# One decoder step: splits, rounding and reloads moved at four seams of a tuned kernel

### What does this kernel compute?

```
def layer_end(x, gate, y, w_out, g_post):
    return x + gate * rms_norm(y @ w_out, g_post)

def short_conv_mixer(h, conv_buf, w_in, w_conv, w_out):
    b_g, c_g, v, z = jnp.split(h @ w_in, 4, axis=-1)
    ...
    y = b_g * conv * jax.nn.silu(z)
    return y @ w_out, padded[:, -(CONV_WIDTH - 1):]

def shared_latent_kv(x, pos, g_in, w_down, g_latent):
    ckv, kpe = jnp.split(rms_norm(x, g_in) @ w_down, [KV_LORA_RANK], axis=-1)
    return rms_norm(ckv, g_latent), rope(kpe, pos)

def mla_output(o_lat, z, w_kv_up, w_out):
    o = jnp.einsum('bthc,chv->bthv', o_lat, w_kv_up[..., QK_NOPE_DIM:]).reshape(b, t, D_ATTN)
    return (o * jax.nn.silu(z)) @ w_out
```

### What does the change do?

- Second output projection: the high and low parts of the first feature half are split as soon as their rows are final; the first token half needs no sample, the second needs heads 0 to 7. The split of the second token half stands between the gates of sample heads. TensorE waits for the last head only ahead of the second weight chunk. Tiles are moved in the memory so that nothing is overwritten (`wv_ring`, `q_lat`, `q_rope_sample`, `wk2`).
- First output projection: the splits stand sooner in the last convolution unit. In both projections the first block difference (`mix_first`) is made ahead of the rest, and the second remainder of the differences one product sooner.
- Both norms: a root of one column is taken ahead of the last squares; the token columns of the second half are summed first; the reciprocal is spread by transposes.
- Norm between the layers: tiles 0 to 7 and x's third group come back ahead of weight chunks W_KV and W_KV + 1; those chunks' remainders move from GpSimd to VectorE; the first tile is scaled from PSUM; rounding stands ahead of the square.

```diff
--- before.py
+++ after.py
...
         V = at("values", po + 10496, [P, QT, G * VD])
-        QLAT = at("q_lat", po + 12544, [P, CT, NB, P])
-        QPS = at("q_rope_sample", po + 16640, [ROPE, NB, H, NS])
+        QLAT = at("q_lat", po + 14336, [P, CT, NB, P])
+        QPS = at("q_rope_sample", po + 12544, [ROPE, NB, H, NS])
         PGA = at("page_t", po, [P, 6, PGT])
...
         QS = at("q_batch", po + 11008, [P, CT * P + P])
-        WV = at("wv_ring", po, [P, G, CT * VD])
+        WV = at("wv_ring", xo + 4608, [P, G, CT * VD])
         ao = place(4 * CH)
...
         SIN = at("sin", ao + T, [P, T])
-        WK = [at("wk0", ao, [P, CT * P]), at("wk1", ao + CT * P, [P, CT * P]), at("wk2", po + 17664, [P, CT * P])]
+        WK = [at("wk0", ao, [P, CT * P]), at("wk1", ao + CT * P, [P, CT * P]), at("wk2", po + 13568, [P, CT * P])]
         CKV = at("latent", ao + 2 * T, [P, CT * T])
...
                 x_back(g)
-            load_w(Chunk(W_KV))
-            load_w(Chunk(W_KV + 1))
-            park_pair(0, PAIRS - 2)
             sp.wait_ge(w_used, pair_operand(0, PAIRS - 1, 4).at(1))
-            sp.wait_ge(y_parked, pairs_parked(0, PAIRS - 1))
+            sp.wait_ge(y_parked, pairs_parked(0, PAIRS - 2))
             b1_back(0, 4)
...
             x_back(2)
+            load_w(Chunk(W_KV))
+            park_pair(0, PAIRS - 2)
+            load_w(Chunk(W_KV + 1))
             sp.wait_ge(w_used, pair_operand(0, PAIRS - 1, 6).at(1))
+            sp.wait_ge(y_parked, pairs_parked(0, PAIRS - 1))
             b1_back(8, 12)
...
                 rest(Chunk(1, 2, i), CH2)
-            pool.wait_ge(w_lo_ready, W_KV)
+            pool.wait_ge(w_lo_ready, W_KV + 2)
             assert (W_PAIR2 - W_KV) % 2
-            with pool.Fori(0, (W_PAIR2 - W_KV) // 2) as i:
-                rest(Chunk(W_KV, 2, i))
-                rest(Chunk(W_KV + 1, 2, i))
+            with pool.Fori(0, (W_PAIR2 - W_KV) // 2 - 1) as i:
+                rest(Chunk(W_KV + 2, 2, i))
+                rest(Chunk(W_KV + 3, 2, i))
             rest(Chunk(W_PAIR2 - 1))
...
                     pe.wait_ge(s, n + BEGUN)
-                for b, o in enumerate(TOKENS):
+                for b, o in (*enumerate(TOKENS[3:], 3), *enumerate(TOKENS[:3])):
+                    if b == 0:
+                        pe.wait_ge(added[1], n + 1 + BEGUN)
                     last = pe.matmul(PS[:, 6, b:b + 1], ACC[:, o:o + P], small("ones", 0, 1), start=True, stop=True)
...
                     a, o = b // 3, o - b // 3 * HALF
-                    last = pe.matmul(PS[:, 6 + a, o:o + P], RC[:, 8 + b:9 + b].broadcast_to([P, P]), ident, start=True, stop=True)
+                    last = pe.transpose(PS[:, 6 + a, o:o + P], RC[:, 8 + b:9 + b].broadcast_to([P, P]), ident)
                 last.then_inc(cols_made, 1)
...
-            def plain_pair(first, split):
+            def plain_pair(first, split, free=None):
                 early, late = ((1, 2), (3, 4)), ((5, 7), (6, 8))
                 plain_part(first, (0, 1), (B11, B12), True, split, early)
+                if free:
+                    pe.wait_ge(*free)
                 plain_part(first + 1, (2, 7), (B11, B12), True, split, early)
...
-            plain_pair(Chunk(W_OUT), o_ready)
+            plain_pair(Chunk(W_OUT), o_ready, (so_evac, H + SO_BEGUN))
             for q in range(1, PAIRS):
...
                     y_high(0, 0, 0)
+                round_part(operand(m, u, 6), RA22[:, :], a22_landed, n * 16 + (A21_TURNS + 16))
+                if last:
                     y_high(0, 0, 1)
-                round_part(operand(m, u, 6), RA22[:, :], a22_landed, n * 16 + (A21_TURNS + 16))
                 if not last:
...
             y_high(0, 1, 1)
+            round_plain(0)
             silu(KT - 1)
-            round_plain(0)
             y_high(1, 0, 0)
...
                 q = PAIRS - 1
+                act.activation(RC[:, 7:8], RC[:, 6:7], ACT.Sqrt)
                 pair_square(y, q, 0, 0)
...
                 pair_square(y, q, 1, 0).then_inc((co, wo)[y]["sq"][1], 1)
-                pair_scale(y, q, 1)
                 if y == 0:
                     round_w(Chunk(W_KV + 1))
+                pair_scale(y, q, 1)
...
             column_root(1)
-            act.wait_ge(cols_made, 2)
+            act.wait_ge(normed, 1)
             act.activation(halves(R1[:, :]), PS[:, 6:8, 0:HALF], ACT.Copy).then_inc(rstd_out, 1)
...
                 act.wait_ge(x1_ready, k + 1)
+                act.activation(OH[:, k * T:(k + 1) * T], X[:, k * T:(k + 1) * T], ACT.Copy, scale=small("gin", k, 1)).then_inc(xg_hi, 1)
                 if k >= 2:
...
                 act.activation(TT[k % 2][:, :], X[:, k * T:(k + 1) * T], ACT.Square).then_inc(x1sq[k % 2], 1)
-                act.activation(OH[:, k * T:(k + 1) * T], X[:, k * T:(k + 1) * T], ACT.Copy, scale=small("gin", k, 1)).then_inc(xg_hi, 1)
                 if k % 2 and k >= 3:
...
+            act.wait_ge(olt_done, NB)
+            for h in range(2):
+                split_high(0, 0, h, o_hi)
+            act.wait_ge(so_evac, H // 2 + SO_BEGUN)
+            for h in range(2):
+                split_high(0, 1, h, o_hi)
             act.wait_ge(so_evac, H + SO_BEGUN)
-            for a in range(2):
-                for h in range(2):
-                    split_high(0, a, h, o_hi)
             for h in range(2):
...
+            def mix_out(out, x, y):
+
+                dve.tensor_tensor(part_block(B1, *out), part_block(B1, *x), part_block(B1, *y), ALU.subtract).then_inc(t_raw, 1)
+                raws[0] += 1
+                dve.wait_ge(t_raw, raws[0])
+
+            def mix_first(y):
+
+                dve.wait_ge((y_ready, o_ready)[y], 4)
+                mix_out((0, 0), (0, 1), (0, 0))
+
             def unit(m, u, consume, last=False, first=False):
...
                 consume(4)
+                if last:
+                    y_low(0, 0, 0)
                 dve.wait_ge(w_used, operand(m, u, 4).at(1))
...
                 if last:
-                    y_low(0, 0, 0)
                     y_low(0, 0, 1)
+                    y_low(0, 1, 0)
+                    y_low(0, 1, 1)
                 dve.wait_ge(part_evac, evacuated(n, "u3"))
...
                     part_lo(Chunk(W_PLAIN), WR[:, 0, :])
-                    y_low(0, 1, 0)
-                    y_low(0, 1, 1)
+                    mix_first(0)
                 dve.wait_ge(w_used, operand(m, u, 6).at(1))
...
             dve.sem_inc(gain_ready, 1)
...
             def mixed_out(kind, kh, a, hi, raw):
...
                 dve.wait_ge((y_ready, o_ready)[y], 8)
-                mix_out((0, 0), (0, 1), (0, 0))
                 mix_out((0, 1), (1, 1), (0, 1))
...
                 part_lo(pair_operand(y, 1, 0), RA11)
+                mixed_out(1, 1, 1, 7 + 4 * y, 11 + 4 * y)
...
                 c = slice(a * HALF, (a + 1) * HALF)
-                last = dve.tensor_tensor(ACC[:, c], ACC[:, c], SQ[1][:, c], ALU.add)
-                if a == 0:
-                    last.then_inc(s["sq_used"][1], 1)
+                dve.tensor_tensor(ACC[:, c], ACC[:, c], SQ[1][:, c], ALU.add).then_inc(s["sq_used"][1], 1)
...
                 part_lo(pair_operand(y, q, 1), RS1[:, :])
-                if q == 1:
-                    mixed_out(1, 1, 1, 7 + 4 * y, 11 + 4 * y)
                 part_sum(RA21[:, :], RA11, RA21[:, :], ALU.subtract, (raw_landed[0], pair_raw(y, q, 0)), (part_sums, summed(n, 1)))
...
                     pair_add(y, q, 0)
-                    pair_half(y, 1)
+                    if y == 0:
+                        part_lo(Chunk(W_KV), WR[:, W_KV % 2, :])
                 dve.wait_ge(w_used, pair_operand(y, q, 6).at(1))
...
                 dve.wait_ge(part_evac, evacuated(n, "c21"))
+                if q == PAIRS - 1:
+                    pair_half(y, 1)
...
                 pair_half(y, 0)
+                if y == 0:
+                    part_lo(Chunk(W_KV + 1), WR[:, (W_KV + 1) % 2, :])
                 for j in range(2):
...
-            def residual(r, which, s, before, ready, end=None):
+            def residual(r):
                 for j in range(2):
-                    dve.wait_ge(s["scaled"][j], KT // 2)
-
-                def add(n):
-                    c = slice(which[n] * T, (which[n] + 1) * T)
-                    dve.wait_ge(normed, before + n + 1)
-                    dve.tensor_tensor(X[:, c], X[:, c], B1[:, c], ALU.add).then_inc(ready, 1)
-                    if end:
-                        end(n)
-
-                for n, t in enumerate(which):
+                    dve.wait_ge(co["scaled"][j], KT // 2)
+                for t in range(KT):
                     if t % 4 == 0:
                         dve.wait_ge(x_landed[t // 4], 64 if t < 12 else 80)
+                    if t == 1:
+                        dve.wait_ge(rstd_out, 1)
                     c = slice(t * T, (t + 1) * T)
-                    dve.tensor_tensor(halves(B1[:, c]), halves(B1[:, c]), r, ALU.mult).then_inc(normed, 1)
-                    if n:
```

(21 more changed lines are left out.)

### What does the profiler show before the change?

One profiled execution on the slowest core, in us unless ns is written; L12 is line 12 of the kernel. 1 busy time (PEld: TensorE's weight loads), 2 busy tenths in 40 slices (PEclk: granted clock), 3 DMA queues, 4 the chain that ended last, 5 costly groups with the idle time before them and its releaser, 6 DMA issues. The chain is left out here.

```text
span 2141.9 us, 42027 instructions
## 1 busy us (share of the span) xinstructions
PE 2031.0 (95%) x16188; PEld 1878.9 (88%) x16188; DVE 1265.5 (59%) x1886; ACT 774.2 (36%) x1162; POOL 223.0 (10%) x103
## 2 busy tenths in 40 slices
PE   6789999999999999989979999999999989989995
PEld 4689999999999999989979999999888865559995
DVE  2687777777777777887768620213443342229776
ACT  3143333333333333454545432223444331124542
POOL 0100000000000000000014333333122200001001
PEclk9899999999999999999989999999999999999997
DMA  9955556556656555735464222334221358852457
GB/s 364 400 184 193 195 206 210 191 189 210 207 192 208 187 187 202 265 104 161 126 253 159 78 69 89 99 122 162 77 72 65 98 170 257 257 163 81 131 161 209
DMA packets 133473, 372.29 MB, mean 174 GB/s; under 512 B 13378, under 2 KB 40898, under 8 KB 131074
## 3 DMA queue, kind: packets, MB, share of 16 engines
q1 hardware_dynamic: 132226, 368.59, 51.0%
q0 software_dynamic: 1152, 2.36, 0.6%
HBM read 343.11 MB, written 27.79 MB: 173 GB/s over the span
## 5 line engine op out<-in xcount | busy, mean ns | idle before, releaser
L679 POOL TENSOR_TENSOR w_lo<-w_raw,w_hi 128x1024 fp32r<-128x1024 f32 (+1 forms) x91 | 215.7, 2371 | 1726.0 <-ACT w_hi L1282 1726.0
L1338 ACT ACTIVATE w_hi<-w_raw 128x1024 fp32r<-128x1024 f32 x180 | 190.5, 1058 | 340.4 <-PE ps L787 187.0
L1803 DVE TENSOR_TENSOR w_lo<-w_raw,w_hi 128x1024 fp32r<-128x1024 f32 x184 | 225.3, 1224 | 121.5 <-ACT w_hi L1338 118.0
L783 PE MATMUL ps<-operand_hi,w_hi 128*128 128x288 f32 x1080 | 290.0, 295 | 0.0
L783 PE MATMUL ps<-operand_lo,w_hi 128*128 128x288 f32 x1080 | 289.7, 294 | 0.0
L783 PE MATMUL ps<-t_hi,w_hi 128*128 128x288 f32 x992 | 272.8, 301 | 3.5 <-ACT w_hi L1338 2.1
L783 PE MATMUL ps<-t_lo,w_hi 128*128 128x288 f32 x992 | 267.8, 296 | 0.0
L783 PEld LDWEIGHTS ps<-operand_hi,w_hi 128*128 128x128 f32 x1080 | 202.8, 188 | 0.1
L783 PEld LDWEIGHTS ps<-operand_lo,w_hi 128*128 128x128 f32 x1080 | 202.8, 188 | 0.0
L1282 ACT ACTIVATE w_hi<-w_raw 128x1024 fp32r<-128x1024 f32 (+1 forms) x91 | 92.8, 1020 | 297.9 <-PE ps L724 186.4
L783 PEld LDWEIGHTS ps<-t_hi,w_hi 128*128 128x128 f32 x992 | 187.2, 189 | 13.1 <-issue 11.2
(11 more groups left out here) (324 smaller groups left out, 3872.7 us busy)
## 6 DMA issues: line engine op xcount, KB each, us to landing
w_raw<-wstream SPq DMA_DIRECT2D x177, 512.0 KB, 3.4
ada_ring<-adastream SPq DMA_DIRECT2D x114, 512.0 KB, 4.6
a<-wstream SPq DMA_DIRECT2D x90, 512.0 KB, 4.8
s<-wstream SPq DMA_DIRECT2D x45, 512.0 KB, 3.4
ada_first_ring<-adastream SPq DMA_DIRECT2D x36, 512.0 KB, 9.9
ada_third<-adastream SPq DMA_DIRECT2D x32, 512.0 KB, 6.5
page_t<-pages SPq DMA_DIRECT2D x48, 330.0 KB, 3.4
x_residual<-x_in SPq DMA_DIRECT2D x8, 1152.0 KB, 9.5
```

The source lines that it names most:

```text
L679: pool.tensor_tensor(WL[:, n.slot, 0:width], WR[:, n.slot, 0:width], WH[:, n.slot, 0:width].bitcast(F32), ALU.subtract).then_inc(w_lo_read ...
L783: pe.matmul(PS[:, bank, 0:HALF], WH[:, c.slot, k * P:(k + 1) * P], x(k), start=(first and k == 0 and x is hi), stop=False, skip_group_chec ...
L1338: act.activation(WH[:, c.slot, :], raw, ACT.Copy).then_inc(w_hi_ready, 1)
L1803: dve.tensor_tensor(WL[:, c.slot, :], raw, WH[:, c.slot, :].bitcast(F32), ALU.subtract).then_inc(w_lo_ready, 1)
```

### How fast was the old version?

| what | us |
|---|---|
| median of 3 runs (lowest to highest) | 2142.25 (2141.07 to 2142.81) |
| the profiled execution | 2143.84 |
| its span | 2141.9 |
| TensorE busy in it | 2031.0 (95%) |
| VectorE busy | 1265.5 (59%) |
| ScalarE busy | 774.2 (36%) |
| GpSimd busy | 223.0 (10%) |

### What was expected?

TensorE was taken as 95% busy, with gains only in its waits at projection starts and norms: 5.7 + 2.5 + 3.3 + 0 = 11.5 us, so 2131 us, 2124 to 2138 us 8 times in 10.

### Did it help?

The edit hardly moved the run time (-0.49%).

| kernel | median us | lowest to highest | ratio to before, 95% interval |
|---|---|---|---|
| before (8 runs) | 2143.19 | 2140.67 to 2147.35 | |
| changed (8 runs) | 2133.78 | 2129.9 to 2137.73 | 0.9951 [0.9941, 0.9961] |

The changed kernel is 9.4 us faster by the medians. The forecast was 2131 us.

What follows compares the result with a forecast made beforehand.

Steps and rivals of the forecast that it cites:

- Second projection, forecast 5.7 us: Second output projection: early rows ready before the last head give back 3.2 us, and by estimate 2.5 us more.
- The first term: Second projection's start: TensorE's 3.2 us wait for the first split rows is given back.
- The second term: Second projection: one difference made sooner and VectorE's chain behind the splits ending earlier, by estimate 2.5 us more.
- First projection, forecast 2.5 us: First output projection: one 2.6 us block difference moves into VectorE's idle time, gaining 2.5 us.
- The last norm, forecast 3.3 us: End of the kernel: table load ahead, spreading by transposes and summing by halves, together 3.3 us.
- The spreading by transposes: Last norm: transposes may halve the 2.9 us spreading.
- The sums by halves: Last norm: summing by halves saves about 0.7 us.
- The table load's 1.28 us: Last norm: the table load, 1.28 us, goes ahead.
- The norm between the layers, forecast 0 us net: Middle norm, called the doubtful place: delay of the weight chunk behind returning tiles expected to eat the gain.
- the 3.3 us of a norm: Middle norm: the same 3.3 us as at the last norm, counted as a gain there.
- at most 2.6 us of stalls: Middle norm: VectorE's 4.79 us standing for parked tiles should go, of which TensorE feels at most 2.6 us.
- 8.3 us by the forecast: Middle norm: 3.5 MB of returning tiles ahead of the next weight chunk, at 427 GB/s, take 8.3 us.

### Why was the prediction right in sum, and what its steps missed?

The kernel took 2133.78 us where 2131 us was forecast with 2124 to 2138 us around it: 9.4 us gained of the 11.5 us forecast. The main cause of the gain is that TensorE no longer waits for splits and block differences at the starts of the two output projections, and runs less of what follows at the lower clock. With the second projection's early splits alone put back to their old place the changed kernel took 2139.25 us, with the first projection's part alone put back (its splits, the rounding of its first plain chunk and its first block difference) 2139.78 us: 5.5 and 6.0 us above the change. (Their sum is more than the gain because a third change, the next one, took some back.) The main cause of the shortfall is the new order of the queue around the norm between the layers, which alone made the old kernel 8 us slower (1.0038 of before) and without which the changed one takes 2127.76 us. That the sum came out so near is in part luck, as the steps missed to both sides: the norm between the layers cost 2.5 us that were not counted, the last norm gave 1.1 us less than counted, the first projection 1.5 us more.

**Second projection, forecast 5.7 us, measured 5.5 us.** The step was that the early rows hold tokens and heads that are final before the last sample head, so that 3.2 us of TensorE's wait go, and that VectorE's chain of differences then ends sooner, for another 2.5 us. The first term held: TensorE's first product now starts in the same moment as the last head's product ends, and the projection takes 187.5 us and not 193.0 us. The second term came out in its number only. The chain of differences does end 5.6 us sooner behind the last head (18.8 and not 24.4 us), but TensorE's waits behind its first product sum to 3.7 us (1.7 and 1.9) where they summed to 3.1 us (2.6 and 0.5). What makes up for it is the clock, which the forecast had left out: behind the wait the granted clock was 0.81 over 6 us, and it is 1.00 without it. Over the whole projection, from the last head's product on, the rows are, first for the kernel before, then for the changed one (the number behind the five busy times is the clock):

```profile
1920.12:2113.12 193.00, 186.12 (x1369) 184.07 (x1368) 153.37 (x160) 97.57 (x140) 5.68 (x2) 0.98 0.45 145
```

```profile
1914.09:2101.60 187.51, 183.24 (x1369) 181.07 (x1367) 148.68 (x155) 94.89 (x138) 5.17 (x2) 1.00 0.46 149
```

The clock is 1.00 or 0.99 there in all five profiled kernels with the early splits and 0.98 in all three without them.

**First projection, forecast 2.5 us, measured 4.0 us.** The mechanism held: splits move into VectorE's gaps, one block difference of 2.56 us is made sooner, its chain gets shorter, and the wait for a weight remainder falls from 3.2 to 0.8 us. Some of the wait moved on: the next rounded part is waited for 2.3 us where it was 1.2 us. In all, TensorE's waits in this projection fell from 6.3 to 3.7 us, about the 2.5 us forecast. The term was too small because it left out the clock here too: over 918 to 945 us the granted clock rose from 0.86 and 0.89 to 0.92 and 0.95, in two stretches of 12 and 15 us, which is some 1.6 us.

**The last norm, forecast 3.3 us, measured 2.2 us.** Three terms were added up (they come to 3.4 us). The spreading by transposes, six records in 0.87 us in place of 12 in 2.52 us, gave 1.65 us, more than the half that was forecast; a part of it is the clock, as the old spreading ran at a granted clock of 0.60 and the new one ends at 1.00 (at 0.50, in the other norm, the six took 1.54 us). The sums by halves start 0.5 us sooner behind the last product (1.21 and not 1.68 us), in place of the 0.7 us forecast. The table load's 1.28 us was the mis-sized term: it had been read at the other norm, where ScalarE came to it only as the sums ended; here the load had run from 2115.11 to 2116.39 us under the column sums, which ended at 2116.27 us, so that its move gave 0.1 us. No run put this norm back alone, but the stretch from the last product to the end of the spreading took 6.35 and 6.38 us in the two profiled kernels with the old form and 4.12 to 4.13 us in the six with the new one.

**The norm between the layers, forecast 0 us net, measured 2.5 us lost.** This is the step that missed most. Its mechanism was foretold with its number: 3.5 MB of tiles ahead of a chunk, at 427 GB/s, so that ScalarE rounds the chunk near 1090 us; it was rounded at 1089.63 us, and TensorE stood 12.1 us, 8.7 us more than before. The balance was drawn wrongly. The gains set against it were the 3.3 us of a norm and at most 2.6 us of stalls. The stretch from the first projection's last product to the down projection's fourth tile shows both sides:

| | queue's old order | queue's new order |
|---|---|---|
| engines as before | 73.3 us | 79.9 us |
| engines as changed | 72.0 us | 75.8 us |

With the queue left as it was, the engines' new order gains 1.3 us and no more, as the residual then waits 4.06 us for its tiles; the queue's new order costs 3.8 us on top of it, and 6.5 us in the old kernel. On the way to the residual alone 6.9 us were lost: TensorE's first sum behind the residual, which had started 13.2 us after the last product, starts 20.0 us after it. The down projection gave back 4.4 us of that, 2.6 us of it by the waits that went. Moving the rounding behind the root with the queue left in its new order cut the 12.1 us to 1.2 us and the kernel to 2129.88 us, which shows that the wait was the chunk in program order; it does not get the rest, since the chunk is needed a little later anyway and the parked tiles come late.

The Trainium skill, in "DMA: Bandwidth & Descriptors", section "Queues, rings and completion order", says that descriptors are taken in ring order on each engine of a queue. The trace agrees: the chunk issued 1.3 us behind the tiles is rounded 13.7 us after its issue, and when it was issued ahead of them, with the engines' order unchanged, 5.1 us after, without a wait of ScalarE for it.

What stays open is the exact size of the loss: putting the queue's order back is worth 6.0 us by the medians and 3.8 us in the stretch between landmarks of one profile each, the intervals of the two ratios overlap slightly, and runs of one kernel lie up to 12 us apart. Of the engines' changes at this norm (remainders on VectorE and not on GpSimd, the first tile scaled from PSUM, the rounding ahead of the square) none was run by itself.

### What carries over to other kernels?

When a reload is moved ahead in a queue, price everything that then stands behind it: bytes ahead divided by the rate at which that queue saturates give the delay of the next item (8.3 us by the forecast, and the chunk was rounded 8.6 us later behind its issue than with the tiles behind it), and every engine that serves that item in program order ahead of other work stands still with it. Work that needs no last result (early rows, tokens without the late part, a table load, the first of a chain of differences) belongs into the idle time ahead of the last result; its gain is the wait and the slower products behind the wait. Put work on data that may land late behind the critical handover on its engine, not ahead of it, and time the reordering of the queue by itself.

### What did the runs show of the hardware?

After TensorE's wait of 12.1 us the granted clock was 0.50, the lower of its two levels (1.2 and 2.4 GHz), and the norm itself ran in it. The changed kernel from 1084 to 1108 us (the stretch, its length, busy time of TensorE, weight loads, VectorE, ScalarE and GpSimd, clock, DMA):

```profile
1084.00:1092.00 8.00, 0.00 (x0) 0.00 (x0) 1.21 (x2) 2.15 (x4) 0.00 (x0) 0.57 0.72 239
1092.00:1100.00 8.00, 4.23 (x18) 3.77 (x18) 5.08 (x11) 3.65 (x7) 0.00 (x0) 0.50 0.99 330
1100.00:1108.00 8.00, 7.05 (x30) 6.30 (x31) 7.31 (x12) 4.86 (x8) 0.00 (x0) 0.65 0.77 256
```

The 12 records of the column sums took 2.69 us here and 1.47 us at the end of the kernel, the six transposes 1.54 us and 0.87 us; there the granted clock was 1.00.

An instruction of VectorE with two inputs took longer while GpSimd made a weight remainder. The scale table of the last norm's gains, 0.30 us in the kernel before, took 2.51 us in the changed one:

```profile
1922.07 2.51 DVE L1756 SCALAR_TENSOR_TENSOR mod_scale<-mod,small 128x144 f32<-128x144 f32 x1
```

```profile
1921.65 2.76 POOL L680 TENSOR_TENSOR w_lo<-w_raw,w_hi 128x1024 fp32r<-128x1024 f32 x1 [208.52 <-ACT w_hi L1287]
```

It starts 0.4 us into GpSimd's 2.76 us and ends 0.2 us behind them. The Trainium skill, in "GPSIMD Engine Reference", section "Specifications", says that GpSimd shares SBUF interfaces with VectorE and names instructions with two SBUF inputs; the two rows agree with it. The 2.2 us are hardly a new cost, though. In the kernel before the same two remainders of GpSimd fell on the three block differences behind that table, which took 11.36 us in all where one by itself takes 2.56 us, 3.7 us too long together:

```profile
1931.95 0.30 DVE L1746 SCALAR_TENSOR_TENSOR mod_scale<-mod,small 128x144 f32<-128x144 f32 x1
...
1933.13 11.36 DVE L2008 TENSOR_TENSOR tiles<-tiles 128x2304 f32<-128x2304 f32 x3 [0.15 <-DVE acc L2404]
```

In the changed kernel they fall on the table and on two differences (7.38 us together), 4.5 us too long in all. No run moved them, so what this costs either kernel stays open.
